# A new front for a hybrid decoder layer: channel-major input, rstd applied at eviction, 1024-token units, later weight groups issued at the fifth slice of x

## The edit

Both halves of x now arrive channel-major from the host (`xpt`, `xot`, `xst`): 16 slices of 128 channels by 1024 tokens. A slice is multiplied by the norm's weight and cast, with no transpose and no rstd: on ScalarE and VectorE in turn for the prefix, on GpSimd for the own tokens. Squares go to ScalarE, their sum over slices to VectorE (`acc_p`, `acc_a`) and GpSimd (`acc_b`), and a matmul with ones sums over the partitions; Ln and Exp make `rstdB`. The units are 22 of 128 channels by 1024 tokens in two PSUM banks; VectorE evicts each once, times `rstdB`, and runs the taps over 1024 tokens. Three and a half units run slice by slice while the prefix arrives. The first weight group is cut by slices of channels; channel blocks 4 to 9 are issued once the fifth slice of x has been converted, blocks 10 and 11 late. k and v are evicted in groups, the sample's convolution goes to GpSimd, and the transposed own units are evicted by ScalarE. The diff below is its core.

```diff
     xo = din("xo", [HALF, D])
-    xpv = din("xpv", [HALF, D])
     xs = din("xs", [TS, D])
+    xpt = din("xpt", [128, NK, HALF])
+    xot = din("xot", [128, NK, HALF])
...
-    xin = A.ring("xin", 2, [128, D], F32)
-    xn = A.ring("xn", 2, [128, D], BF16)
+    xr = A.ring("xr", 6, [128, HALF], F32)
+    cacc = xr[4:6]
...
+    xph = Place(nc, T_AT, SBUF_HI).ring("xph", 8, [128, HALF], F32)
+    xpx = Place(nc, XP_AT, XP_END).ring("xpx", 4, [128, HALF], F32)
+    acc_p = xpx[3]
+    xslot_p = xph + xr[0:5] + xpx[0:3]
+    xdk = Place(nc, DK_AT, XI_AT).ring("xdk", 2, [128, HALF], F32)
+    xwx = Place(nc, DK_AT - 8192, DK_AT).ring("xwx", 2, [128, HALF], F32)
+    xslot_o = xr[0:4] + xdk + xwx + xr[0:4] + xwx + xr[0:3]
+    rstdB = Place(nc, W2_AT, W2_AT + 4096).put("rstdB", [128, HALF], F32)
+    acc_a = Place(nc, W2_AT + 4096, W2_AT + 8192).put("acc_a", [128, HALF], F32)
+    acc_b = Place(nc, W2_AT + 8192, W2_AT + 12288).put("acc_b", [128, HALF], F32)
 
...
+    UB = [0, 2, 4, 6] + [(0, 2, 6)[i % 3] for i in range(6)] + [(0, 2)[i % 2] for i in range(12)]
+
+
+    XT = {5: (0, 1), 6: (2,), 7: (3, 4), 8: (5,), 9: (6,), 10: (7,), 11: (8,), 12: (9,), 13: (10,), 14: (11, 12), 15: (13,), 16: (14,),
+          18: (15, 16), 19: (17,), 20: (18,), 21: (19,)}
+    OSQ = {4: (0, 1, 2, 3), 5: (4, 5, 6, 7), 6: (8, 9), 7: (10, 11), 8: (12, 13), 9: (14, 15)}
+    ADD = {4: (2,), 5: (4, 6), 6: (8,), 7: (10,), 8: (12,), 9: (14,)}
...
+    def pe_unit_bank(n, half):
+        b = UB[n] + half
+        old = B.freed[b]
+        B.freed[b] = ('dve.conv', 'ev', n)
+        if old is not None and not (half == 1 and old[0:2] == ('dve.conv', 'ev')):
+            pe.wait_ge(*at(*old))
+        return b
+
+    def pe_unit_k(n, half, k):
+        src = hTp[:, k, half * 512:(half + 1) * 512] if n < NP else hT[:, k, half * 512:(half + 1) * 512]
+        cc = CC[n]
+        return pe.matmul(bank(UB[n] + half), lhsT=wxb[cc // 4][:, cc % 4, k], rhs=src, start=(k == 0), stop=(k == NK - 1))
+
+    def pe_unit(n):
+        if n < NP:
+            if n >= 4:
+                pe.wait_ge(*at(XW[n], 'xw', n))
+        for half in range(2):
+            pe_unit_bank(n, half)
+            for k in range(NK):
+                if n == NP and half == 0:
+                    pe.wait_ge(*at('pool.cv', k))
+                i = pe_unit_k(n, half, k)
+        i.then_inc(*sig('pe.xb', n))
+
+    def pe_start():
+        for n in range(3):
+            pe_unit_bank(n, 0)
+            pe_unit_bank(n, 1)
+        pe_unit_bank(3, 0)
+        for k in range(NK):
+            pe.wait_ge(*at('act.sq' if k % 2 else 'dve.acc', 'cv', k))
+            if k in XG:
+                pe.wait_ge(*at(XGSEM[XG.index(k)], 'x0', k))
+            for n in range(4):
+                for half in range(1 if n == 3 else 2):
+                    i = pe_unit_k(n, half, k)
+                if k == NK - 1 and n < 3:
+                    i.then_inc(*sig('pe.xb', n))
+        pe.wait_ge(*at('cst', 'cst'))
+        pe.wait_ge(*at('dve.acc', 'p', NK - 1))
+        for half in range(2):
+            if half == 1:
+                pe.wait_ge(*at('act.rs', 'ln', 'p', 0))
+            pe.matmul(bank(7), lhsT=onesf, rhs=acc_p[:, half * 512:(half + 1) * 512], start=True, stop=True).then_inc(*sig('pe.ss', 'p', half))
+        pe.wait_ge(*at('act.rs', 'ln', 'p', 1))
+        pe_unit_bank(3, 1)
+        for k in range(NK):
+            i = pe_unit_k(3, 1, k)
+        i.then_inc(*sig('pe.xb', 3))
+
+    def pe_ss_own():
+        pe.wait_ge(*at('dve.acc', 'o', 14))
+        pe.wait_ge(*at('pool.cv', 'acc', 15))
+        for half in range(2):
+            b = pe_bank(rsel['r'], ('ss', 'o', half), ('act.rs', 'ln', 'o', half))
+            c = slice(half * 512, (half + 1) * 512)
+            pe.matmul(bank(b), lhsT=onesf, rhs=acc_a[:, c], start=True, stop=False)
+            pe.matmul(bank(b), lhsT=onesf, rhs=acc_b[:, c], start=False, stop=True).then_inc(*sig('pe.ss', 'o', half))
+        pe.wait_ge(*at('dve.acc', 's'))
...
     def pe_front():
-        pe.wait_ge(*at('dve.one', 'const'))
-        for t in range(4):
-            pe_norm('in', t, LO)
-        for n in range(4):
-            pe.wait_ge(*at(XSEM[n], 'x0', n))
-            if n == 0:
-                pe.wait_ge(*at('dve.nT', 'in', 3, 1))
-            pe_xb(n, (4 + n,))
-            if n >= 1:
-                pe_norm('in', 3 + n, LO)
-        pe_norm('in', 7, LO)
+        pe_start()
         for n in range(4, NX):
-            g, cc = ORDER[n]
             m = n - NP
+            pe_unit(n)
             if m == 0:
-                pe_ch(10)
-                pe_ch(11)
+                rsel['r'] = (4, 5, 6, 7)
+            if m == 7:
+                rsel['r'] = (4, 5)
+            if m == 9:
+                rsel['r'] = (4, 5, 6, 7)
+            for k in XT.get(n, ()):
+                pe_xtr(k)
+            if n == 9:
...
+    def act_sq(k):
+        act.wait_ge(*at('pool.cv', k))
+        act.activation(out=xslot_o[k], in_=xslot_o[k], func=AF.Square).then_inc(*sig('act.sq', 'o', k))
...
+            if k % 2:
+                act.activation(out=hTp[:, k], in_=xslot_p[k], func=AF.Copy, scale=nrms[:, 0, k:k + 1]).then_inc(*sig('act.sq', 'cv', k))
+            else:
+                act.wait_ge(*at('dve.acc', 'cv', k))
+            act.activation(out=xslot_p[k], in_=xslot_p[k], func=AF.Square).then_inc(*sig('act.sq', 'p', k))
...
+    def dve_ev(n):
+        dve.wait_ge(*at('act.rs', 'rstd', 'p' if n < NP else 'o'))
+        dve.wait_ge(*at('pe.xb', n))
+        if n >= 2:
+            dve.wait_ge(*at('act.tap', 'h2', n - 2))
+            dve.wait_ge(*at('dve.conv', n - 2))
+        tt(cbuf[n % 2][:, 3:3 + HALF], ps[:, UB[n] * 512:UB[n] * 512 + HALF], rstdB, ALU.mult, 'dve.conv', 'ev', n)
 
     def dve_conv(n):
-        cc = ORDER[n][1]
+        cc = CC[n]
         cb, acc = cbuf[n % 2], cacc[n % 2]
...
+    def pool_cv(k):
+        pool.wait_ge(*at(XOSEM[k], 'xo', k))
+        if k < NK:
+            pool.tensor_scalar(out=hT[:, k, 0:HALF], in0=xslot_o[k], scalar1=nrms[:, 0, k:k + 1], scalar2=None,
+                               op0=ALU.mult).then_inc(*sig('pool.cv', k))
+        else:
+            ptt(hT[:, :, HALF:TALL], xslot_o[k].rearrange("p (k t) -> p k t", k=NK), bc(nrms[:, 0, :].unsqueeze(2), [128, NK, TS]),
+                ALU.mult, 'pool.cv', 's')
+
+    def pool_add(k):
+        pool.wait_ge(*at('act.sq', 'o', k))
+        if k > 3:
+            pool.wait_ge(*at('pool.cv', 'acc', k - 2))
+        ptt(acc_b, xslot_o[k], xslot_o[1] if k == 3 else acc_b, ALU.add, 'pool.cv', 'acc', k)
+
...
+        for j, k in enumerate(XG):
+            ke = (XG + (NK,))[j + 1]
+            pool.dma_start(out=wxb[0][:, :, k:ke, :], in_=w_xbc[0, :, :, k:ke, :]).then_inc(*sig(XGSEM[j], 'x0', k, by=16))
+        pool.wait_ge(*at('dve.acc', 'cv', 4))
+        for cc in range(4, 10):
+            pool.dma_start(out=wxb[cc // 4][:, cc % 4], in_=w_xbc[cc // 4, :, cc % 4]).then_inc(*sig(XW[cc], 'xw', cc, by=16))
+        pool.wait_ge(*at('dve.acc', 'p', NK - 1))
+        for k in range(8):
+            pool_cv(k)
+        pool_add(3)
+        pool_add(5)
+        pool_cv(8)
+        pool_cv(9)
+        pool_add(7)
+        pool_cv(10)
+        pool_cv(11)
+        pool_add(9)
+        pool.wait_ge(*at('dve.acc', 'o', 4))
+        pool.wait_ge(*at('pool.cv', 'acc', 5))
+        load_w('dk')
+        pool_cv(12)
+        pool_cv(13)
+        pool_add(11)
+        pool_cv(14)
+        pool_cv(15)
+        pool_add(13)
+        pool.wait_ge(*at('dve.acc', 'o', 12))
+        pool.wait_ge(*at('pool.cv', 'acc', 13))
+        for cc in (10, 11):
...
-        def load_x(t):
-            rows = NORM['in'][t][0]
-            src = xpv[t * 128:(t + 1) * 128, :] if t < 8 else (xo[(t - 8) * 128:(t - 7) * 128, :] if t < 16 else xs)
-            if t >= 6:
...
+        sp.dma_start(out=nrms, in_=nrm.rearrange("p (a b) -> p a b", a=4)).then_inc(*sig('nrm', by=16))
+        for k in range(NK):
+            sp.dma_start(out=xslot_p[k], in_=xpt[:, k, :]).then_inc(*sig(XSEM[k], 'xp', k, by=16))
+        sp.wait_ge(*at('dve.acc', 'p', NK - 1))
+        for k in range(NK + 1):
+            if k >= 8:
+                f = {8: 2, 9: 3, 10: 2, 11: 3, 12: 6, 13: 7, 14: 8, 15: 9, 16: 10}[k]
+                sp.wait_ge(*(at('pool.cv', 'acc', f) if f % 2 else at('dve.acc', 'o', f)))
+            sp.dma_start(out=xslot_o[k], in_=xot[:, k, :] if k < NK else xst).then_inc(*sig(XOSEM[k], 'xo', k, by=16))
+        sp.wait_ge(*at('dve.acc', 's'))
```

More of the change, by code:

```diff
@@ L218, in build @@
     nsq = M.put("nsq", [128, 9], F32)
+    rcol = M.put("rcol", [128, 17], F32)
+    pcq = M.put("pcq", [128, 144], F32)
     W2_AT = M.top
@@ L530, in pe_dt @@
         m.then_inc(*sig('pe.dt', tag))
[L532 to L542, removed]
@@ L556, in pe_xs, with pe_kv @@
[L556 to L559, removed]
+    def pe_kv(*tiles):
+        b = pe_bank(rsel['r'], ('kv', tiles[0]), ('act.kv', tiles[-1]))
```

(119 more changed lines are left out.)

711 lines of the change are left out of this document (355 added, 356 removed).

## The computation

```python
def rmsnorm(x, w):
    xf = x.astype(jnp.float32)
    y = xf * lax.rsqrt(jnp.mean(xf * xf, axis=-1, keepdims=True) + EPS)
    return (y * w.astype(jnp.float32)).astype(x.dtype)

def causal_conv(xbc, buf, w, bias):
    T = xbc.shape[1]
    xp = jnp.concatenate([buf.astype(xbc.dtype), xbc], axis=1)
    out = bias
    for k in range(CONV_WIDTH):          # 4
        out = out + xp[:, k:k + T] * w[k]
    return jax.nn.silu(out), xp[:, -(CONV_WIDTH - 1):]

def mixer(h, pos, ssm0, conv0, kbuf, vbuf, lp):     # h = rmsnorm(x, norm_mix), 2048 wide
    proj = h @ lp['w_in']
    z, xbc, dt_raw, q, k, v = jnp.split(proj, [s1, s2, s3, s4, s5], axis=-1)   # xbc 1536 wide
    xbc, conv_new = causal_conv(xbc, conv0, lp['conv_w'], lp['conv_b'])
    xs, bm, cm = jnp.split(xbc, [SSM_WIDTH, SSM_WIDTH + SSM_GROUPS * D_STATE], axis=-1)
    dt = jax.nn.softplus((dt_raw + lp['dt_bias']).astype(jnp.float32))
    y, ssm_new = ssd_scan(xs, dt, a, bm, cm, ssm0)      # then gate, norm, attention, w_out
    ...

def layer(x, ...):
    mix, ... = mixer(rmsnorm(x, lp['norm_mix']), ...)
    x = x + mix
    x = x + cross_attn(rmsnorm(x, lp['norm_x']), mk, mv, lp)
    x = x + ffn(rmsnorm(x, lp['norm_ffn']), lp)
```

## The kernel as it stood

| | us |
|---|---|
| three runs | 1852.29, 1952.85, 1997.31 |
| median of the three | 1952.85 |
| span of the profiled execution, core 7 | 1847.9 |
| spans of the eight cores | 1832.6 to 1847.9 |
| TensorE busy over the span | 1717.1 (93%) |
| VectorE busy | 722.2 (39%) |
| ScalarE busy | 534.3 (29%) |
| GpSimd busy | 366.9 (20%) |

### Profiler output for the unedited kernel

How to read it: one execution, slowest core, us unless ns; L and a number is a source line. 1 busy time by engine, 2 the same in 40 slices (tenths; PEclk the granted TensorE clock), 3 DMA queues, 4 the chain that set the end, 5 groups by cost and what they waited for, 6 DMA issues and landing times.

```text
span 1847.9 us, 34330 instructions; the slowest of 8 cores (1832.6 to 1847.9 us)
## 1 busy us (share of the span) xinstructions
PE 1717.1 (93%) x12958; PEld 981.5 (53%) x12958; DVE 722.2 (39%) x1438; ACT 534.3 (29%) x837; POOL 366.9 (20%) x578
## 2 busy tenths in 40 slices
PE   1888889979998999879999999999999999999996
PEld 1444555434443445544446854478446844674473
DVE  2676776538884225164112311123112411241137
ACT  5676544237783056353010000100000000001004
POOL 0211211038883011120110200102010201120100
PEclk9999999989997999889999999999999999999998
DMA  9761234232336987961541733437242724272444
GB/s 220 142 165 42 47 54 75 45 90 81 104 98 144 204 174 144 157 109 24 92 75 31 119 54 68 75 53 126 46 69 38 124 46 69 47 115 46 69 93 193
DMA packets 66143, 173.97 MB, mean 94 GB/s; under 512 B 8224, under 2 KB 13088, under 8 KB 62368
## 3 DMA queue, kind: packets, MB, share of 16 engines
q0 software_dynamic: 49344, 111.24, 36.7%
q1 hardware_dynamic: 15776, 60.40, 10.2%
q10 hardware_dynamic: 864, 0.15, 0.0%
HBM read 263.58 MB, written 21.42 MB: 154 GB/s over the span
## 4 chain that ended last, share of the span: by engine, by line
PE 79%; DVE 7%; DMA 5%; issue 4%; ACT 3%; DVEq 0%; POOL 0%; SPq 0%; ACTq 0%; POOLq 0%
PE ps L507 67%; PE ps L654 3%; PE ps L666 2%; DMA xine<-xpv 2%; DMA wblk<-cm 1%; PE ps L522 1%; DMA wd<-w_down 1%; DVE cacc L1677 1%; DVE ymix L1915 1%; DMA xin<-xo 1%; DVE yA L1607 1%; PE ps L732 1%; PE ps L735 1%; DVE h0f L1607 1%; ACT xn L1172 1%
## 5 line engine op out<-in xcount | busy, mean ns | idle before, releaser
L507 PE MATMUL ps<-mixT,wg 128*128 128x512 bf16 (+1 forms) x2112 | 347.7, 318 | 2.1 <-DVE mixT L1607 2.1
L507 PE MATMUL ps<-mixT,wu 128*128 128x512 bf16 (+1 forms) x2112 | 346.0, 317 | 0.0
L1574 ACT ACTIVATE sg<-ps 128x512 f32<-128x512 f32 (+1 forms) x132 | 62.4, 473 | 858.8 <-PE ps L507 855.2
L1607 DVE TENSOR_TENSOR aT<-sg,ps 128x512 bf16<-128x512 f32 (+1 forms) x132 | 70.3, 532 | 569.8 <-PE ps L507 569.3
L507 PE MATMUL ps<-wd,aT 128*128 128x256 bf16 x2432 | 271.0, 273 | 6.2 <-DVE aT L1607 3.5
L507 PEld LDWEIGHTS ps<-wd,aT 128*128 128x128 bf16 x2432 | 235.6, 98 | 34.0 <-issue 7.2
L507 PEld LDWEIGHTS ps<-mixT,wg 128*128 128x128 bf16 x2112 | 161.7, 98 | 169.3 <-issue 4.5
L507 PEld LDWEIGHTS ps<-mixT,wu 128*128 128x128 bf16 x2112 | 161.3, 98 | 165.9
L1607 DVE TENSOR_TENSOR resid<-resid,ps 128x256 f32<-128x256 f32 (+2 forms) x344 | 157.3, 463 | 184.5 <-PE ps L507 182.1
L507 PE MATMUL ps<-wblk,mixT 128*128 128x512 bf16 (+1 forms) x576 | 128.3, 382 | 0.0
L2375 POOL DMA_DIRECT2D wg<-w_gate x88 | 46.9, 555 | 388.0 <-PE ps L507 372.5
(11 more groups left out here) (327 smaller groups left out, 1911.3 us busy)
## 6 DMA issues: line engine op xcount, KB each, us to landing
wg<-w_gate POOLq DMA_DIRECT2D x88, 256.0 KB, 6.8
wu<-w_up POOLq DMA_DIRECT2D x88, 256.0 KB, 9.5
wd<-w_down POOLq DMA_DIRECT2D x50, 320.0 KB, 6.5
xin<-xo SPq DMA_DIRECT2D x8, 1024.0 KB, 5.9
h0f<-sssm SPq DMA_DIRECT2D x16, 512.0 KB, 4.3
s_ssm<-h0f SPq DMA_DIRECT2D x16, 512.0 KB, 4.7
wblk<-w_out POOLq DMA_DIRECT2D x16, 512.0 KB, 13.8
xin<-xo SPq DMA_DIRECT2D x32, 256.0 KB, 10.0
```

Source lines behind the costliest of these rows:

```text
L507: i = pe.matmul(out, lhsT=lhs[k], rhs=rhs[k], start=(k == 0), stop=(k == n - 1))
L1574: act.activation(out=sg[k % 2][:, 0:gsz], in_=bank(B.of[('fg', n, c2, gi)])[:, 0:gsz], func=AF.Silu).then_inc(*sig('act.sg', n, c2, gi))
L1607: dve.tensor_tensor(out=out, in0=in0, in1=in1, op=op).then_inc(*sig(*(mark or ('dve.step',))))
```

## Forecast, written ahead of the run

VectorE was taken as the limit from 70 us, ending at 268 us; q would start near 260 us, 46 us earlier, with a few microseconds given back: 1852.3 - 42, about 1810 us, range 1782 to 1852.

## On the chip

Run time went up by 1.3%.

The changed kernel is slower by 1.3%: the ratio of its time to that of the kernel before is 1.013, with a 95% interval of 1.0106 to 1.0155. Its four runs took 1871.17 to 1876.61 us, median 1873.8. The prediction was 1810 us. Against the one run of before that is left, 1852.29 us, the loss is 21.5 us; by the ratio it is 24 us, on a kernel before of about 1850 us (1873.8 / 1.013), and the runs of before beside the experiments took 1846 to 1860 us.

A forecast was written before the change was run, and what follows sets the result against it.

The forecast's parts named there:

- The transposes of x and their evictions: Before q: TensorE's transposes and their VectorE evictions are removed, two groups of 16 at 1.22 us, about 38 us.
- the 70 forecast: At the start: the prefix rstd was put near 70 us, after the last slice of x.
- x was to land by 62 us: At the start: six more weight blocks share the queues, so x's last slice lands near 62 us, against 40.6 before.
- the matmuls of the first units hidden under it: At the start: the matmuls of three and a half units are hidden while the prefix arrives.
- VectorE's work behind 70 us: From 70 us to q: VectorE is the limit, units about 138 us and other work some 60, ending at 268 us.
- two units ahead: Before q: TensorE leads VectorE by up to two units, so q starts near 260 us, 46 us earlier.
- GpSimd's 16 casts and 7 additions: Own tokens, from about 68 us: casts at 1.43 us and additions at 2.69 us, some 42 us in all.
- The own units were to start near 115 to 120 us: Behind GpSimd's list: own units can start then, about when VectorE's pace lets TensorE get there.
- The way to the other side: Own tokens: GpSimd, x slots and ScalarE's squares wait in turn, own rstd 40 us late, 1850 us; 0.38 for within 2%.
- The taps were put at 1.5 us: VectorE's units from 70 us: each of 22 units costs 1.37 + 3 x 1.5 us, with gaps about 138 us.
- "A few microseconds": In the q stage, where VectorE is behind: a few microseconds of the 46 us gain are given back.

## Afterwards

### Why the prediction was wrong

**The main cause.** The forecast was 1810 us and the kernel took 1873.8 us, 24 us more than before by the ratio of 1.013; 15 of them lie before z, the projection behind q, and 8 in the stage behind. The main cause is that the own rstd (the factor 1/rms of the core's own tokens) comes late, at 166 us in the median, and that nearly all of TensorE's work on the own tokens lies behind it. The change takes transposes and ScalarE evictions out and puts a new job in their place: the own tokens' cast, their squares and the sum of these, which must be complete before any own unit can be evicted. Between the prefix rstd and the own rstd the changed kernel took 92.8 us. VectorE was busy 86.2 of 91 us there (core 5) and GpSimd 72.8, with TensorE standing still for 22.5 us; the rest of the work, 232 us up to the first matmul of z, came behind it. With the own casts moved to ScalarE and the weight blocks issued late it was 83.6 us and the kernel 0.7% slower than before; with the own additions also cut to 8 columns it was 69.7 us and the kernel 0.4% faster than before (0.9962, 0.9942 to 0.9983). From 1.013 to 0.9962 are 31 us, more than the whole loss of 24: 23 of them are this stretch, and 8 lie in the stage behind z, of which more below.

**What held up, and what only seemed to.** The transposes of x and their evictions did go, and VectorE was indeed the busiest engine behind the start, up to the own rstd. The prefix rstd came at 71.6 us in the median, against the 70 forecast, but not by the way forecast: x was to land by 62 us with the matmuls of the first units hidden under it. On core 7 the last slice of x was there by 55 us, and the matmuls were not hidden. TensorE waited 40.2 us for the first weight group, the last piece of it until 64 us, and ended its matmuls at 72 us:

```profile
PE ps L557 <- DMA wxb<-w_xbc: 40.2, 4, 23.3
```

So an early x and late weights offset each other, which is luck.

**The step that failed: one list where there are two stages.** The prediction summed VectorE's work behind 70 us, 198 us of it, let it run without a gap to 268 us and put q, two units ahead, at 260. The first matmul of q came at 308 us in the median. VectorE's work was not the larger for it: on core 5 it was busy 171 us from the first eviction at 80 us to q at 313 us. But it ran all but without a gap only to 171 us. From there to q it was busy 84.8 of 142 us: 57 us of idle time that the sum does not have. TensorE can run two units ahead at most, as far as the program gives units banks of PSUM, so its own share of work was not done early, and it came in one piece behind the own rstd. z began 231 to 234 us after the own rstd in every variant that kept the own taps, whether that rstd came in the median at 70 or at 93 us behind the prefix's. With the own taps cut to 8 columns, some 41 us of VectorE's work behind that point, the stretch shrank by only 13 us (cores 0 to 3). Two stages with different limits cost the sum of the two larger terms; the forecast took the larger of two sums.

**The mis-sized term.** GpSimd's 16 casts and 7 additions were put at 42 us, by the rate of another cast of the same size (1.43 us). A cast with a factor per partition took 2.84 us at the least and 3.3 us in this stage, so its list was some 70 us, and its end no longer fell before VectorE's. The own units were to start near 115 to 120 us; the own rstd came at 166 us in the median. With the prefix taps of VectorE cut to 8 columns the own rstd came only 12.5 us earlier: GpSimd's queue was right behind.

**The way to the other side that the prediction named.** It was that GpSimd, the reuse of the x slots and ScalarE's squares wait on each other in turn, the own rstd comes 40 us late and the time is 1850 us. The delay came, 46 us and more, and the time was worse. The waits were small: on core 7 GpSimd was busy 70.8 of the 90 us from 78 to 168, and waited 6.4 us for slices of x and 3.1 us for ScalarE's squares. The lists of GpSimd and VectorE were long themselves.

**The missing term: the two engines hold each other off.** The taps were put at 1.5 us; alone they take 1.28, which would have been better than forecast. Beside GpSimd they took 1.91. With the own casts moved to ScalarE, three taps took 4.06 us beside a quiet GpSimd and 6.00 beside one of its additions; with no own cast or addition left on GpSimd all were at 1.281 us. VectorE's own additions, of two tiles in SBUF, went from 1.23 to 2.29 us in the same way (the mean of seven on core 7), and the evictions, with one operand in PSUM, stayed at 1.22 us. With no own cast or addition on GpSimd, and all the additions on VectorE, the stretch from the prefix rstd to the own rstd was 82.8 us, 10 less than in the changed kernel. The Trainium skill, in "SBUF — State Buffer", section "Who interferes with whom", says that a VectorE instruction with two SBUF inputs contends with a GpSimd instruction that reads SBUF, and that one with at most one SBUF input, outside the modes that use both pairs of ports, does not; by that rule, the trace agrees for all three. The Trainium skill calls that pair of ports an exclusive lock there, and in the same page's "Terms" says that the loser fully blocks. An addition on VectorE that began 0.19 us behind a GpSimd addition of 2.38 us lost 2.04 us, which nearly bears that out. Beside the casts it does not hold: the taps lost 13.6 us with GpSimd's additions alone (32 x 0.42), 17 us in the changed kernel (27 x 0.63) and 18.4 us with 16 unneeded casts put beside the additions (27 x 0.68), so by this estimate 16 casts of 3.3 us cost the taps 3 to 5 us; there the measurement decides.

**What the clock took.** From the start to z TensorE had 2306 matmul records before and 2078 after on core 7, and was busy 311.2 us in 388 and 311.1 us in 401. The transposes of x went, 21.4 us of busy time. Matmuls that are new, with ones for the sums of squares and for the columns of rstd, took 11.4 us, and the same 320 matmuls of the prefix units took 81.9 us where they had taken 75.9. That goes with the granted clock, 0.96 before and 0.90 after, as means of stretches at the two levels of 2.4 and 1.2 GHz (core 7, before and after); that the clock alone made the 6 us is not shown.

```profile
0.00:388.00 388.00, 311.17 (x2306) 170.72 (x2306) 236.01 (x561) 201.87 (x312) 53.68 (x170) 0.96 0.45 97
```
```profile
0.00:401.00 401.00, 311.12 (x2078) 162.52 (x2078) 248.83 (x375) 162.96 (x229) 116.29 (x95) 0.90 0.43 93
```

Core 5 shows how it falls: TensorE was busy 0.15 of the 10 us from 106 to 116 us, and the granted clock of that stretch and the next was 0.72 and 0.77.

```profile
106.00:116.00 10.00, 0.15 (x1) 0.00 (x0) 9.69 (x6) 6.78 (x9) 7.25 (x3) 0.72 0.54 190
116.00:126.00 10.00, 8.47 (x39) 4.10 (x40) 9.69 (x8) 4.29 (x5) 10.00 (x4) 0.77 0.39 115
```

The Trainium skill, in "TensorE: Matmul & The Clock Gate", section "What's actually happening", has the clock depend on how busy the engine was lately; this stretch agrees.

**What the forecast gave too little to the stage behind.** "A few microseconds" were to be given back in the q stage; from first q to first z it took 90 us, not 82. VectorE still had the last taps, the sample's k and v and the split of the decay sums to do, and TensorE waited 9.5 us in this stage on core 7, 7.9 of them for VectorE, where it had waited 5.3 us before. And the unchanged stage from z on was 8 us longer. Here TensorE was given the lower clock for longer: five of the eight cores had a fall between 480 and 520 us that no core of the kernel before had, core 0 for instance:

```profile
501.00:518.00 17.00, 15.47 (x103) 6.41 (x103) 11.39 (x22) 9.80 (x15) 10.92 (x8) 0.70 0.40 125
```

TensorE was busy 2.99 of the 4 us from 500 to 504 there, ahead of this fall, and 3.55 of the 4 us from 476 to 480, ahead of another fall that followed it. Core 1 was busy 3.55 of the 4 us at the same place of its work, from 469 to 473, and had no fall. So the rows do not tell what made the clock fall here.

With the own additions cut to 8 columns, and with all of them on VectorE, this stage was back at 161 us. These two also ran on another chip than the kernels that showed 168 us and more. The chip alone does not decide it: with the own casts on ScalarE and the blocks issued late, six cores of one execution took 168.6 us and more and two took 160.7 us, and with the own taps cut cores 0 and 2 took 161.5 us and cores 1 and 3 took 172 us. Why the clock falls there in some variants and cores and not in others stays open; no run isolates it, and 8 of the 24 us hang on it.

**The second half of the change.** Issuing the weight blocks at the fifth slice and not at the thirteenth made no difference that could be measured: 1.0108 (1.0079 to 1.0138) late against 1.0130 (1.0106 to 1.0155) early. The piece of the first group's weights that TensorE waited for landed at 47 us on core 7 either way, and the last piece was not earlier with the late issue.

### What to carry to other kernels

When a sum must be complete before a block's results may leave PSUM, count the work before and behind that point apart, each with its own slowest engine, and add the two; then ask how far the other engines may run ahead. When work is moved to GpSimd beside VectorE, look at whether both read two tiles of SBUF: the addition that GpSimd takes off may cost VectorE more (1.95 us here) than doing it (1.23 us). And price an operation by a row of the same kind, not of the same size.

### What the hardware showed that was not expected

- A tap (scalar_tensor_tensor) of 128x1024 float32 took 1.281 us beside a quiet GpSimd, less than twice the 0.75 us that one of 512 columns took in the kernel before.
- GpSimd's cast to bfloat16 with a factor per partition took 2.84 us at 128x1024, twice the plain cast's 1.43 us.
- One GpSimd addition of 2.75 to 3.29 us made three taps on VectorE 1.95 us longer; sixteen casts of 3.3 us cost 27 taps 3 to 5 us in all, by the estimate above.
- With TensorE busy 15.47 of 17 us, the granted clock of a stretch was still 0.70 in the state-chunk stage of the changed kernel.
